# Triangular inverses of the RWKV scans in stacked 64x64 blocks, built one chunk ahead of the states

## The diff under test

The inverse of a 128x128 triangular matrix is put together from the inverses of its two diagonal 64x64 blocks and one corner block. The two diagonal blocks of a head are stacked on the two halves of the partitions, so that X, Y, R and NA have 256 columns for four heads instead of 512, and each level works on eight 64x64 products instead of four of 128x128. Five levels are walked instead of six, and the corner is then made from two more products (F, C). ScalarE resets X and Y to the identity and puts the full inverse (Yfull) together. The loops on the engines are reordered: iteration q builds the inverse of chunk q and does the state steps of chunk q - 1 among the first steps of that. The products with the keys and rates go between later levels; the sign of the rates is put into Bt, so their negative masks go, and of the rates only the half with r is kept. (Deleted lines of the three round loops are left out here, since the kernel above shows them.)

```diff
@@ -33,7 +34,8 @@
 
 NE1 = NKEY
 HALF = NE1 // 2
-LEVELS = 7
+LEVELS = 6
+Q = P // 2
...
 SLOTS = 3
@@ -101,8 +103,8 @@
...
-IDENT, LT, LE, GT, GE, NLT, NLE, NGT, NGE, ONES, BLK, KEY1, KEY2 = range(13)
-NMAT = 11
+IDENT, LT, LE, GT, GE, TRI, EYE, ONES, BLK, KEY1, KEY2 = range(11)
+NMAT = 9
...
-        levels = ctx.enter_context(nc.sbuf_tensor("levels", [P, 2 * LEVELS, P], U8))
+        levels = ctx.enter_context(nc.sbuf_tensor("levels", [P, 2 * LEVELS, Q], U8))
...
@@ -227,11 +229,13 @@
         Kt = [at(147 + 6 * d, 2, TOK) for d in range(2)]
         base = (159, 87)
         KAR = [at(base[d], 2, 2, 256) for d in range(2)]
-        BAR = [at(base[d] + 4, 2, 2, 256) for d in range(2)]
-        NA = [at(base[d] + 8, 2, 2, P) for d in range(2)]
-        Xi = [at(base[d] + 10, 2, 2, P) for d in range(2)]
-        Yi = [at(base[d] + 12, 2, 2, P) for d in range(2)]
-        Ri = [at(base[d] + 14, 2, 2, P) for d in range(2)]
+        BAR = [at(base[d] + 4, 2, 2, P) for d in range(2)]
+        Yfull = [at(base[d] + 6, 2, 2, P) for d in range(2)]
+        NAc = [at(base[d] + 8, 2, 2, Q) for d in range(2)]
+        NAoff = [at(base[d] + 9, 2, 2, Q) for d in range(2)]
+        Xc = [at(base[d] + 10, 2, 2, Q) for d in range(2)]
+        Yc = [at(base[d] + 11, 2, 2, Q) for d in range(2)]
+        Rc = [at(base[d] + 12, 2, 2, Q) for d in range(2)]
         Vt = at(175, NTILE, 256)
         KB = [at(181 + 2 * d, 2, 256) for d in range(2)]
         Zs = [at(103 + d, 256) for d in range(2)]
@@ -350,6 +354,8 @@
 
         block = ctx.enter_context(nc.Block())
         ORDER = [[0, 1, 2, 3, 4, 5], [1, 0, 5, 4, 3, 2]]
+        BLOCKS = [slice(0, Q), slice(Q, P)]
+        NEAR, FAR = (BLOCKS[0], BLOCKS[1]), (BLOCKS[1], BLOCKS[0])
         fL = float(P)
...
@@ -588,105 +594,192 @@
                     give(last, b)
...
             pe.wait_ge(sem("d_prep"), 2)
...
+            halves = (slice(0, 64), slice(64, P))
+            def chunk_products(q, d):
+                g = ORDER[d][q]
+                own = [slice(g * P + 64 * k, g * P + 64 * k + 64) for k in range(2)]
+                near, far = (0, 1) if d == 0 else (1, 0)
+                for hp in range(2):
+                    take(pe, f"nn{q}{d}{hp}", 2 * d + hp)
+                for t in range(2):
+                    for k, blk in enumerate(BLOCKS):
+                        for hp, hs in enumerate(halves):
+                            o = bank(2 * d + hp)
+                            mm(o[blk, t * Q:(t + 1) * Q], AR[d][hs, t, g, 0, blk], Bt[d][hs, t, own[k]])
+                        for hp, hs in enumerate(halves):
+                            o = bank(2 * d + hp)
+                            mm(o[blk, (2 + t) * Q:(3 + t) * Q], Bt[d][hs, t, own[k]], AR[d][hs, t, g, 0, blk])
+                    for hp, hs in enumerate(halves):
+                        last = mm(bank(2 * d + hp)[FAR[d], (4 + t) * Q:(5 + t) * Q], AR[d][hs, t, g, 0, FAR[d]],
+                                  Bt[d][hs, t, own[near]])
+                        if t == 1:
+                            give(last, 2 * d + hp)
+            def key_products(q, d):
+                g = ORDER[d][q]
+                for hp in range(2):
+                    take(pe, f"kar{q}{d}{hp}", 4 + hp)
+                for t in range(2):
+                    for hp, hs in enumerate(halves):
+                        last = mm(bank(4 + hp)[:, t * 256:(t + 1) * 256], Kt[d][hs, t, g * P:(g + 1) * P],
+                                  AR[d][hs, t, g, :, :].rearrange("p a b -> p (a b)"))
+                        if t == 1:
+                            give(last, 4 + hp)
+            def rate_products(q, d):
+                g = ORDER[d][q]
+                for hp in range(2):
+                    take(pe, f"bar{q}{d}{hp}", 6 + hp)
+                for t in range(2):
+                    for hp, hs in enumerate(halves):
+                        last = mm(bank(6 + hp)[:, t * P:(t + 1) * P], Bt[d][hs, t, g * P:(g + 1) * P],
+                                  AR[d][hs, t, g, 1, :])
+                        if t == 1:
+                            give(last, 6 + hp)
+            def transposed_keys(q, d):
+                g = ORDER[d][q]
+                b = take(pe, f"kbt{q}{d}", 4 + d)
+                for t in range(2):
+                    tr(bank(b)[:, t * P:(t + 1) * P], Kt[d][:, t, g * P:(g + 1) * P])
+                for t in range(2):
+                    last = tr(bank(b)[:, (2 + t) * P:(3 + t) * P], Bt[d][:, t, g * P:(g + 1) * P])
+                give(last, b)
+            def heads_blocks():
+                return itertools.product(range(2), range(2), BLOCKS)
+            def level_first(q, d, lv):
+                pe.wait_ge(sem(f"inv{d}"), LEVELS * q + lv)
+                b = take(pe, f"R{q}{d}{lv}", 2 * d)
+                for hp, t, blk in heads_blocks():
+                    o = (2 * hp + t) * Q
+                    last = mm(bank(b)[blk, o:o + Q], NAc[d][blk, hp, t, :], Yc[d][blk, hp, t, :])
+                give(last, b)
+            def level_second(q, d, lv):
+                pe.wait_ge(sem(f"invR{d}"), LEVELS * q + lv)
+                b = take(pe, f"PXY{q}{d}{lv}", 2 * d + 1)
+                for hp, t, blk in heads_blocks():
+                    o = (2 * hp + t) * Q
+                    mm(bank(b)[blk, o:o + Q], Rc[d][blk, hp, t, :], Xc[d][blk, hp, t, :])
+                for hp, t, blk in heads_blocks():
+                    o = 256 + (2 * hp + t) * Q
+                    last = mm(bank(b)[blk, o:o + Q], Xc[d][blk, hp, t, :], Rc[d][blk, hp, t, :])
+                give(last, b)
+            def corner_first(q, d):
+                pe.wait_ge(sem(f"inv{d}"), LEVELS * (q + 1))
+                b = take(pe, f"F{q}{d}", 2 * d)
+                for hp, t in itertools.product(range(2), range(2)):
+                    o = (2 * hp + t) * Q
+                    last = mm(bank(b)[NEAR[d], o:o + Q], NAoff[d][FAR[d], hp, t, :], Yc[d][FAR[d], hp, t, :])
+                give(last, b)
+            def corner_second(q, d):
+                pe.wait_ge(sem(f"invR{d}"), LEVELS * (q + 1))
+                b = take(pe, f"C{q}{d}", 2 * d + 1)
+                for hp, t in itertools.product(range(2), range(2)):
+                    o = (2 * hp + t) * Q
+                    last = mm(bank(b)[NEAR[d], o:o + Q], Xc[d][NEAR[d], hp, t, :], Rc[d][NEAR[d], hp, t, :])
+                give(last, b)
+            def state_reads(r, d):
+                g = ORDER[d][r]
+                b = take(pe, f"Z{r}{d}", 6 + d)
+                pe.wait_ge(sem(f"d_KAR{d}"), r + 1)
+                if r > 0:
+                    pe.wait_ge(sem(f"d_state{d}"), r)
+                pe.wait_ge(sem("d_vt"), 3)
+                for t in range(2):
+                    if r > 0:
+                        mm(bank(b)[:, t * P:(t + 1) * P], AR[d][:, t, g, 0, :], Zst[d][:, t, :], True, False,
+                           skip_group_check=True)
                     for hp in range(2):
...
+                        h = 2 * t + hp
+                        last = mm(bank(b)[:, h * 64:(h + 1) * 64], KAR[d][:, hp, t, 0:P],
+                                  Vt[:, g, h * 64:(h + 1) * 64], r == 0, True, skip_group_check=r > 0)
+                give(last, b)
+            def solved(r, d):
+                pe.wait_ge(sem(f"d_Z{d}"), r + 1)
+                pe.wait_ge(sem(f"d_Y{d}"), r + 1)
+                b = take(pe, f"SA{r}{d}", 6 + d)
+                for h in range(4):
+                    last = mm(bank(b)[:, h * 64:(h + 1) * 64], Yfull[d][:, h % 2, h // 2, :],
+                              Zs[d][:, h * 64:(h + 1) * 64])
+                give(last, b)
+            def chunk_results(r, d):
+                g = ORDER[d][r]
+                pe.wait_ge(sem(f"d_SA{d}"), r + 1)
+                pe.wait_ge(sem(f"d_KB{d}"), r + 1)
+                pe.wait_ge(sem(f"d_BAR{d}"), r + 1)
+                b = take(pe, f"YU{r}{d}", 6 + d)
+                if r < NTILE - 1:
                     for t in range(2):
...
+                        mm(bank(b)[:, 256 + t * P:256 + (t + 1) * P], KB[d][:, 0, t * P:(t + 1) * P],
+                           Vt[:, g, t * P:(t + 1) * P], True, False)
+                        last = mm(bank(b)[:, 256 + t * P:256 + (t + 1) * P], KB[d][:, 1, t * P:(t + 1) * P],
+                                  SAs[d][:, t * P:(t + 1) * P], False, True)
+                if g >= NCTX:
                     for t in range(2):
...
+                        mm(bank(b)[:, t * P:(t + 1) * P], AR[d][:, t, g, 1, :], Zst[d][:, t, :], True, False,
+                           skip_group_check=True)
                         for hp in range(2):
                             h = 2 * t + hp
...
+                            mm(bank(b)[:, h * 64:(h + 1) * 64], KAR[d][:, hp, t, P:2 * P],
+                               Vt[:, g, h * 64:(h + 1) * 64], False, False, skip_group_check=True)
+                            last = mm(bank(b)[:, h * 64:(h + 1) * 64], BAR[d][:, hp, t, :],
```

(234 more changed lines are left out.)

20 lines of the change are left out of this document (2 added, 18 removed).

## What the kernel has to compute

```python
def rwkv_scan(prep, d, init, reverse, emit):
    ...
    def step(s, inp):
        w_t, kk_t, kka_t, k_t, v_t = inp[:5]
        s = (s * w_t[:, :, None, :]
             - jnp.einsum('bhvk,bhk->bhv', s, kk_t)[..., None] * kka_t[:, :, None, :]
             + v_t[..., None] * k_t[:, :, None, :])
        y = jnp.einsum('bhvk,bhk->bhv', s, inp[5]) if emit else None
        return s, y
    s, ys = lax.scan(step, init, xs, reverse=reverse)
    return s, (jnp.moveaxis(ys, 0, 1) if emit else None)
```

## Baseline

| | us |
|---|---|
| median of 3 executions | 2248.27 (2246.37 to 2261.69) |
| the profiled execution, its own time | 2251.9 |
| its span | 2250.1 |
| TensorE (PE) busy | 1955.0 (87%) |
| VectorE (DVE) busy | 1438.6 (64%) |
| ScalarE (ACT) busy | 528.5 (23%) |
| share of PE in the chain that ended last | 53% |
| granted TensorE clock, mean | 0.935 of full speed |

### Profiler output for the unedited kernel

How to read it: one execution, slowest core, us unless ns; L and a number is a source line. 1 busy time by engine, 2 the same in 40 slices (tenths; PEclk the granted TensorE clock), 3 DMA queues, 4 the chain that set the end, 5 groups by cost and what they waited for, 6 DMA issues and landing times.

```text
span 2250.1 us, 24301 instructions
## 1 busy us (share of the span) xinstructions
PE 1955.0 (87%) x8740; PEld 1338.0 (59%) x8740; DVE 1438.6 (64%) x2795; ACT 528.5 (23%) x1147; POOL 627.8 (28%) x518
## 2 busy tenths in 40 slices
PE   5799899658888887898999995999999999988992
PEld 2367564127777777543588784999975555433440
DVE  1371744754445443146799999888877778756667
ACT  1300412331111112201110103554534444200000
POOL 0000000000000000000226555666655556644543
PEclk9898899879999999999999997999999999998996
DMA  9111103330000002501579897999999899999996
GB/s 387 38 58 38 47 19 116 113 118 1 1 1 1 1 1 78 194 10 38 175 270 385 324 399 268 368 379 372 368 360 342 321 354 363 360 400 395 408 400 227
DMA packets 126823, 478.02 MB, mean 212 GB/s; under 512 B 14304, under 2 KB 15200, under 8 KB 123632
## 3 DMA queue, kind: packets, MB, share of 16 engines
q0 software_dynamic: 73728, 268.47, 31.7%
q1 hardware_dynamic: 52976, 208.00, 24.5%
HBM read 470.10 MB, written 6.31 MB: 212 GB/s over the span
## 4 chain that ended last, share of the span: by engine, by line
PE 53%; DVE 24%; DMA 15%; issue 4%; ACT 3%; POOL 1%; SPq 1%; DVEq 0%; ACTq 0%; POOLq 0%
PE psum L359 53%; DMA arena<-in_peer_u,idxG 6%; DMA arena<-in_peer_v,idxG 6%; DVE arena L1879 3%; DVE arena L1893 3%; DVE arena L1435 1%; DVE arena L1646 1%; POOL arena L1307 1%; DMA arena<-in_pos 1%; DVE arena L1648 1%; ACT arena L984 1%; DVE arena L1618 1%; DVE arena L1622 1%; DVE arena L1811 1%; DVE arena L1808 1%
## 5 line engine op out<-in xcount | busy, mean ns | idle before, releaser
L359 PE MATMUL psum<-arena 128*128 128x128 f32 (+7 forms) x8522 | 1924.5, 390 | 230.3 <-DVEq L1329 74.4
L359 PEld LDWEIGHTS psum<-arena 128*128 128x128 f32 (+2 forms) x8522 | 1311.0, 195 | 837.1 <-issue 535.5
L1307 POOL DMA_INDIRECT arena<-in_peer_u,idxG x256 | 342.0, 1336 | 1441.2 <-DVEq L1329 1076.8
L1893 DVE SCALAR_TENSOR_TENSOR arena<-arena 128x1024 f32<-128x1024 f32 x254 | 324.9, 1279 | 69.6 <-DMA arena<-in_peer_v,idxG 63.3
L1879 DVE CUSTOM_DVE_ANT_0 arena<-arena 128x1024 f32<-128x1024 f32 x256 | 312.4, 1220 | 80.8 <-DMA arena<-in_peer_u,idxG 79.3
L1307 POOL DMA_INDIRECT arena<-in_peer_v,idxG x256 | 285.3, 1114 | 152.6 <-DVE arena L1879 90.1
L1233 ACT ACTIVATE arena<-iota,arena 128x128 f32<-128x128 f32 x512 | 163.2, 390 | 8.5 <-DVEq L1329 5.5
L1646 DVE COPY_PREDICATED arena<-levels,psum 128x512 f32<-128x512 uint8 x60 | 43.9, 731 | 124.1 <-PE psum L359 124.1
L1239 ACT ACTIVATE arena<-arena 128x512 f32<-128x512 f32 x128 | 91.4, 714 | 135.2 <-PE psum L359 135.2
L1845 DVE TENSOR_TENSOR arena<-arena,psum 128x256 f32<-128x256 f32 x128 | 53.4, 417 | 78.1 <-PE psum L359 78.1
L1161 ACT ACTIVATE arena<-psum 128x512 f32<-128x512 f32 x72 | 43.0, 597 | 216.3 <-PE psum L359 216.3
(11 more groups left out here) (211 smaller groups left out, 784.9 us busy)
## 6 DMA issues: line engine op xcount, KB each, us to landing
arena<-in_peer_ut SPq DMA_DIRECT2D x128, 512.0 KB, 6.6
arena<-in_peer_v SPq DMA_DIRECT2D x128, 512.0 KB, 6.8
arena<-in_ada_w SPq DMA_DIRECT2D x16, 1024.0 KB, 5.3
arena<-in_w_in SPq DMA_DIRECT2D x25, 512.0 KB, 3.5
arena<-in_ada_w SPq DMA_DIRECT2D x4, 2048.0 KB, 14.1
arena<-in_wqT SPq DMA_DIRECT2D x16, 512.0 KB, 4.2
h_scratch<-arena SPq DMA_DIRECT2D x8, 512.0 KB, 5.3
arena<-in_peer_u,idxG POOLq DMA_INDIRECT x256, 7.8
```

What stands on the lines that cost most here:

```text
L359: return pe.matmul(o, l, r, start=start, stop=stop, **k)
L1307: e.indirect_dma_start(rows_in[row % ROWS_IN], None, table, bass.IndirectOffsetOnAxis(ap=idxG[:, tile, c:c + 1], axis=0))\
L1893: stt(acc, x, w, acc, ALU.mult, ALU.add).then_inc(sem("row_used"), 1)
```

## Measured

The kernel now needs 4.2% less time.

The changed kernel takes 2155.08 us (median of 4, 2147.28 to 2155.12) against 2248.53 us: the ratio is 0.9575, 95% interval 0.9541 to 0.9608, 93 us less. A repeat on another occasion gave 2155.53 us, ratio 0.9577 (0.9536 to 0.9618). The profiled span is 2153.3 us, 96.8 us shorter than before.

A forecast was written before the change was run, and what follows sets the result against it. It took the rounds as a serial chain with levels bound by TensorE: 34 + 5 x 46 + 15 = 279 us, plus 6 for collisions, 285 against 370, 85 us off, all reaching the end; expected 2165 us, range 2130 to 2212.

The forecast's parts named there:

- The rounds are a serial chain and TensorE bounds a level: In the six delta-rule rounds before: 370 us, a serial chain; 24 products in 48 instructions take 5.79 us per level.
- Five levels of 6.4 us each: In a round of the kernel before: five levels of 6.4 us each, TensorE streaming 4.75 us of it on the chain.
- A level's small products take 3 to 4 us of TensorE when they overlap, and the level 4.5 us: In each new level: 48 products on 64x64 blocks, 3 to 4 us with overlap; the chain through two copies sets 4.5 us.
- The rival, 120 ns for every small instruction and 2310 us in all: In the levels: blocks don't overlap, a level takes 11.5 us, 5 us more on each of 30; chance of slower 0.05.
- Block products and mask start about 9 us: At the start of a full iteration of the changed rounds: block products and mask start, about 9 us.
- About 46 us: A full iteration: start 9 us, state results 6.5, five levels 22, key products 3, corner and copies 5; 62 before.
- 34 us: The first iteration of the changed rounds, which lacks the state steps, was put at 34 us.
- 9 + 22 + 3 + 5: Within a full iteration, in us: block products and mask start, five levels, key products half hidden, corner and its copies.
- The last iteration, states only, takes 15 us: The last iteration of the changed rounds, with state steps only, was put at 15 us.
- The sum of the iterations, 279 us, and 6 us for collisions: All the changed rounds: 34 + 5 x 46 + 15 = 279 us, plus 6 for collisions, so 285 against 370.

## Review

### Why the prediction came out right, and where a step of it was off

The main cause of the measured 93 us is that the chain of each of the six rounds is shorter in two places, by about as much in each. In the levels, the inverse is built from half-size blocks, whose predicated copies are smaller and whose products overlap in TensorE. Ahead of the levels, the masks are smaller, and the products and masks of keys and rates, which used to stand there, now go between later levels. With the state steps put back in serial order and nothing else changed, the kernel took 2184.58 us, so 64 of the 93 us do not need the overlap of the state steps.

With filler products at the corner as well, that serial kernel took 2150.09 us, and the mean clock of its rounds was nearly that of before (0.91 against 0.92), so the two can be compared part by part. A round with outputs took 47.2 us there and 64.4 us before. Of these 17.2 us the start up to the first level gives 8.8 (13.6 to 4.8 us), and the inverse and what follows it 8.4: the first level 3.7 (9.3 to 5.6), the later levels 7.1 (25.6 to 18.5), less 2.4 that the end takes more (15.9 to 18.3), with the corner in place of a sixth level. Of the start of before, the masks of keys and rates alone took 6.7 us (744.75 to 748.10 and 751.58 to 754.93). This split is read from traces; no run has the small blocks with the old order, or the new order with full blocks.

Overlapping the state steps takes off another 8.5 us of the median with the filler in both kernels, and a fall of TensorE's clock behind the corner costs the changed kernel 14 to 17 us (18 us in its rounds).

- **"The rounds are a serial chain and TensorE bounds a level": right.** What was saved in the rounds reached the end: they shortened by 95 us and the median by 93.
- **"Five levels of 6.4 us each" in a round of before: misread.** The first of them took 9.3 us (758.36 to 767.65) at a mean clock of 0.67, behind a start in which TensorE was busy for 6.9 of 13.6 us. The prediction's own row for it, 7.62 us on the chain where the later levels have 4.75, shows this. So the kernel before already lost clock to idle time, and the prediction had no term for the clock anywhere.
- **"A level's small products take 3 to 4 us of TensorE when they overlap, and the level 4.5 us": right.** Measured were 3.45 us and 4.44 to 4.86 us, against 5.9 and 6.4 before. One 64x64 instruction adds 36 ns where one of 128x128 added 123 ns. With the upper and lower blocks no longer alternating it adds 47 ns, a level takes 0.81 us more and the kernel 2189.1 us. So running neighbours on different quarters of the array is part of the gain. The Trainium skill, TensorEngine Tiling (Array Packing), Key Properties, says that different tiles can load weights and multiply in parallel; the 36 against 47 ns agree with that.
- **The rival, 120 ns for every small instruction and 2310 us in all: refuted** by the 36 ns, and by the 47 ns even with four neighbours on one block.
- **"Block products and mask start about 9 us" in an iteration: undersized.** From the first state read to the first level the iterations with state steps took 10.9 to 12.9 us (531.74 to 542.66 the shortest, 659.67 to 672.52 the longest). The clock is low here (0.50 to 0.60 in the first 8 us of the fourth and the fifth iteration), which the sum had left out.
- **"About 46 us" for a full iteration: right by balance.** The fourth iteration took 46.1 us. Its start was 12.2 us where 9 was said, the state results added 6.9 us to two levels of 9.3 us together (6.5 said), the five levels with the products of keys and rates took 22.0 us (22 and 3 more said), and the corner 5.0 (5 said).
- **"34 us" for the first iteration, which lacks the state steps: right without a reason.** The prediction's own terms without the state results, 9 + 22 + 3 + 5, make 39 us. Measured were 34.6 us, since its start took only 6.5 us.
- **"The last iteration, states only, takes 15 us": the step that missed.** It took 19.1 us at a granted clock of 0.50. With filler products at the corner its clock was 1.00 and it took 10.2 us, so 15 is neither of the two. The prediction gives no working for the 15 and did not ask what would stand ahead of this stage: a corner in which TensorE is busy for 2.18 of 4.60 us while ScalarE puts the inverse together.

```profile
750.00:754.60 4.60, 2.18 (x30) 1.74 (x28) 1.35 (x4) 3.61 (x8) 0.00 (x0) 0.98 0.00 0
754.60:760.00 5.40, 5.36 (x28) 5.24 (x29) 0.00 (x0) 1.14 (x3) 0.00 (x0) 0.50 0.02 5
760.00:766.00 6.00, 6.00 (x31) 6.00 (x30) 0.00 (x0) 1.16 (x3) 0.00 (x0) 0.50 0.00 0
```

These rows of the changed kernel (stretch, length, busy time of TensorE, its weight loads, VectorE, ScalarE, GpSimd, then the granted clock) show the corner at 0.98 and the stage behind it at 0.50.

- **The sum of the iterations, 279 us, and 6 us for collisions: close in part by luck.** Measured were 34.6, 40.9, 41.0, 46.1, 48.2, 46.7 and 19.1 us, 276.6 in all. The second and third iteration were each 5 us shorter than priced: context chunks emit no outputs and have fewer products (681 and 688 instructions against 728), so the state results added only 2 to 3 us to their levels. The other full iterations and the last stage were together 7 us longer. The low clock's 18 us, which the prediction did not have, are hidden in the sum by terms that it had too large: these context iterations, the products of keys, and the 6 us.
- **What the overlap is for.** Without the filler, the serial order costs 29.5 us; with it, 8.5 us. The mean clock of the rounds was 0.77 (serial) and 0.86 without the filler, 0.91 and 0.95 with it. Most of what the overlap of the state steps gives in this kernel thus goes with TensorE getting through less of its work at the low clock; the smaller part is time off the chain.

### What to carry to other kernels

Where a triangular or block-diagonal matrix is worked on with full 128x128 float32 products, two stacked 64x64 blocks whose products alternate between the quarters of the array took six tenths of TensorE's time here: 96 instructions in 3.45 us against 48 in 5.9 us. Their evacuations have half the columns; VectorE's copy of one result took 0.44 us instead of 0.73. About as much was won ahead of the first level, chiefly by moving the masks that only the state steps need to between later levels.

Price a stage's TensorE work by what stands ahead of it as much as by its count: the same state steps took 10.2 us after a busy stretch and 19.1 us after a half-idle one. Idle places of TensorE between short dependent products can be worth filling, even with products that nobody reads (132 instructions more, 14 to 17 us less here).

### What the runs showed of the hardware

- A stage in which TensorE was busy for 18.37 of 19.10 us stayed at the 1.2 GHz level (0.50) to its end, and again in the serial kernel (18.31 of 18.90 us at 0.50). The same state steps ran at 2.4 GHz throughout (1.00, busy for 9.76 of 10.22 us) with fillers in the corner ahead of them.
- The 64x64 products did not pull the clock down: two levels in a row ran at 1.00 with TensorE busy for 4.44 of 4.86 and 4.02 of 4.44 us.

```profile
550.02:554.88 4.86, 4.44 (x105) 3.72 (x105) 3.48 (x12) 0.77 (x3) 0.00 (x0) 1.00 0.01 3
554.88:559.32 4.44, 4.02 (x104) 3.55 (x104) 2.92 (x6) 0.76 (x3) 0.00 (x0) 1.00 0.00 0
```

- Products on the upper and the lower block write the same PSUM bank, on different partitions; alternating between the two an instruction added 36 ns, in groups of four products on one block 47 ns.
